# Moving elementwise work between VectorE, ScalarE and GpSimd in the first stage of a hybrid decoder layer, and reordering the opening of its state-space stage

### Which function is being tuned?

```python
h = rmsnorm(x, norm_mix_g);  z = h @ w_in           # 1024 -> 2312, split into the heads' inputs
y_a = sliding_window_sink_attention(aq, ak, av)     # window 128, four query heads
y_b = s5_mixer(su, ...)                             # state-space model, 16 groups of 64 states
qk  = silu(causal_depthwise_conv(concat(cq, ck)))   # four taps
y_c = sigmoid(co) * headnorm(mlstm_chunkwise(qk, cv, ci, cf))   # chunks of 128
y_d = gelu(gu) * (w_s @ layernorm(gelu(gv)) + b_s)  # spatial gating, chunks of 128
x = x + concat(y_a, y_b, y_c, y_d) @ w_out
x = x + hier_moe(rmsnorm(x))                        # 32 experts, two for each token
```

### Which lines change?

In the first stage: the evictions of the transposed x on VectorE are split, the first half ahead of the gates' addition and the second behind it. The output's mLSTM part is multiplied ahead of the attention part. The first tap of the convolution goes from VectorE to ScalarE. Of the GELU's argument, the square goes from GpSimd to ScalarE and the rest, now one operation, to VectorE behind `qk`; the tanh comes later in ScalarE's order. The scaling of x goes from GpSimd to ScalarE, behind `arow` and ahead of `m_high`; GpSimd keeps the root. In the second stage the loads that VectorE and TensorE need first are issued first and three others behind u, the chain of powers no longer waits for any of them, TensorE transposes u without waiting for the coefficients, and ScalarE turns the first quad's levels in two parts between its evictions.

```diff
--- before.py
+++ after.py
@@ -300,7 +300,7 @@
         probs_ready = sem("probs_ready")
         esink_ready = sem("esink_ready")
         pT_ready = sem("pT_ready")
-        gin_ready = sem("gin_ready")
+        gsq_ready, gin_ready = sem("gsq_ready"), sem("gin_ready")
         gth_ready = sem("gth_ready")
         ge_ready = sem("ge_ready")
         var_ready = sem("var_ready")
@@ -310,7 +310,7 @@
         coth_ready = sem("coth_ready")
         hc_ready = sem("hc_ready")
         rs_ready = sem("rs_ready")
-        conv_tail = sem("conv_tail")
+        conv_tail, tap0_ready = sem("conv_tail"), sem("tap0_ready")
         mask_kept = sem("mask_kept")
         hsq_ready = sem("hsq_ready")
         hss_ready = sem("hss_ready")
@@ -389,7 +389,7 @@
         @block.gpsimd
         def _(pool):
             norm_chain = Chain(pool, pool_norm_chain, 1)
-            chain = Chain(pool, pool_mix_chain, 5)
+            chain = Chain(pool, pool_mix_chain, 3)
 
             pool.sem_inc(xn_ready, 2)
             pool.sem_inc(su_out, 16)
@@ -408,16 +408,12 @@
             nc.gpsimd.memset(cn[:], 0.0).then_inc(cn_ready, 1)
             pool.wait_ge(consts_set, 11)
 
-            def normalise(t, j):
+            def root(t):
                 norm_chain.tile(t)
 
                 pool.wait_ge(sq_done, t + 1)
                 norm_chain(nc.gpsimd.tensor_tensor(rs[:], ss[:], eps[:], ALU.add))
                 nc.gpsimd.tensor_tensor(rs[:], rs[:], minus_half[:, 0:1], ALU.pow).then_inc(rs_ready, 1)
-                pool.wait_ge(rs_ready, t + 1)
-                pass_wait(pool, pool_passed)
-                nc.gpsimd.tensor_scalar(xb[:], xb[:], rs[:, 0:1], None, ALU.mult).then_inc(xn_ready, 1)
-
             def slot(t, j, i, projecting, norming):
                 chain.tile(t)
                 zt = z
@@ -428,14 +424,8 @@
                 nc.gpsimd.tensor_copy(va[:, j, :], zt[:, AV:AV + P]).then_inc(va_ready, 1)
                 nc.gpsimd.tensor_copy(v1[:, :, 0:DH], zt[:, CV:CV + GW].rearrange("p (h d) -> p h d", h=HEADS))\
                     .then_inc(v1_ready, 1)
-
-                guv = zt[:, GU:GU + 2 * GW]
-                chain(nc.gpsimd.tensor_tensor(gsq[:], guv, guv, ALU.mult))
-                pass_wait(pool, pool_passed)
-                chain(nc.gpsimd.tensor_scalar(gsq[:], gsq[:], GELU_A, 1.0, ALU.mult, ALU.add))
-                nc.gpsimd.tensor_tensor(gin[:], gsq[:], guv, ALU.mult).then_inc(gin_ready, 1)
                 if norming:
-                    normalise(t + 2, j)
+                    root(t + 2)
 
                 pool.wait_ge(var_ready, t + 1)
                 chain(nc.gpsimd.tensor_tensor(lrs[:], mv[:, 1:2], eps_twice[:], ALU.add))
@@ -452,8 +442,11 @@
                 nc.gpsimd.tensor_tensor(hrs[:], hrs[:], minus_half[:], ALU.pow).then_inc(hrs_ready, 1)
 
             def prologue():
-                normalise(0, 0)
-                normalise(1, 1)
+                for t in range(2):
+                    root(t)
+                    pool.wait_ge(rs_ready, t + 1)
+                    pass_wait(pool, pool_passed)
+                    nc.gpsimd.tensor_scalar(xb[:], xb[:], rs[:, 0:1], None, ALU.mult).then_inc(xn_ready, 1)
                 pool.wait_ge(weights_in, ALL_IN)
 
             run_slots(pool, slot, prologue)
@@ -486,36 +479,42 @@
                 zt = z
                 if projecting:
                     evac_xT(tp)
+
+                bank[2].wait_full(act, t, 0)
+                nc.scalar.activation(qT[:], b[2][:, 0:2 * P].rearrange("p (c n) -> p c n", c=2), ACT.Copy)\
+                    .then_inc(qkT_ready, 1)
                 act.wait_ge(gates_ready, t + 1)
                 nc.scalar.activation(fa[:], gates[:, 4:8], ACT.Abs).then_inc(fa_ready, 1)
                 act.wait_ge(fa_ready, t + 1)
                 nc.scalar.activation(fy[:], fa[:], ACT.Exp, scale=-1.0).then_inc(fy_ready, 1)
-
-                bank[2].wait_full(act, t, 0)
-                nc.scalar.activation(qT[:], b[2][:, 0:2 * P].rearrange("p (c n) -> p c n", c=2), ACT.Copy)\
-                    .then_inc(qkT_ready, 1)
                 nc.scalar.activation(kT[:, j, :], b[2][:, 2 * P:3 * P], ACT.Copy).then_inc(bank[2].free, 1)
 
                 bank[3].wait_full(act, t, 0)
                 act.wait_ge(conv_tail, t + 1)
                 nc.scalar.activation(cx[:, :, 3:P + 3], b[3][:].rearrange("p (c n) -> p c n", c=4), ACT.Copy)\
                     .then_inc(bank[3].free, 1)
-
+                bank[3].wait_free(act, t, 1)
+                act.wait_ge(conv_tail, t + 1)
+                for c in range(4):
+                    nc.scalar.activation(cv[:, c, :], cx[:, c, 0:P], ACT.Copy, scale=conv_w[:, c, 0:1])\
+                        .then_inc(tap0_ready, 1)
+
+                act.wait_ge(mix_ready, t + 1)
+                nc.scalar.activation(gsq[:], zt[:, GU:GU + 2 * GW], ACT.Square, scale=GELU_A ** 0.5)\
+                    .then_inc(gsq_ready, 1)
                 if norming:
                     act.wait_ge(xn_ready, t + 4)
-                    act.wait_ge(mix_ready, t + 1)
                     square(t + 2)
 
-                act.wait_ge(mix_ready, t + 1)
                 nc.scalar.activation(coth[:], zt[:, CO:CO + GW], ACT.Tanh, scale=0.5).then_inc(coth_ready, 1)
-
-                act.wait_ge(gin_ready, t + 1)
-                nc.scalar.activation(gth[:], gin[:], ACT.Tanh, scale=GELU_B).then_inc(gth_ready, 1)
 
                 if projecting:
                     evac_z(tp, 0)
                 bank[4].wait_full(act, t, 0)
                 nc.scalar.activation(arow, b[4][:, P:2 * P], ACT.Copy).then_inc(arow_ready, 1)
+                if norming:
+                    act.wait_ge(rs_ready, t + 3)
+                    nc.scalar.activation(xb[:], xb[:], ACT.Copy, scale=rs[:, 0:1]).then_inc(xn_ready, 1)
                 act.wait_ge(m_row_ready, t + 1)
                 nc.scalar.activation(m_high[:], m_row[:], ACT.Copy).then_inc(m_high_ready, 1)
                 act.wait_ge(m_signed_ready, t + 1)
@@ -534,6 +533,9 @@
                 if projecting:
                     act.wait_ge(va_ready, t + 1)
                     evac_z(tp, 1)
+
+                act.wait_ge(gin_ready, t + 1)
+                nc.scalar.activation(gth[:], gin[:], ACT.Tanh, scale=GELU_B).then_inc(gth_ready, 1)
 
                 act.wait_ge(snmax_ready, t + 1)
                 for h in range(HEADS):
@@ -587,7 +589,7 @@
 
         @block.vector
         def _(dve):
-            chain = Chain(dve, dve_chain, 53)
+            chain = Chain(dve, dve_chain, 50)
 
             for k in bank:
                 dve.sem_inc(k.free, 1)
@@ -597,8 +599,8 @@
             dve.wait_ge(consts_set, 11)
             dve.wait_ge(gain_in, 16)
 
-            def evac_xT(t):
-                for k in range(2):
+            def evac_xT(t, halves=range(2)):
+                for k in halves:
                     bank[k].wait_full(dve, t, 0)
                     dve.wait_ge(xT_hi_ready, t * 2 + (k + 1))
                     nc.vector.tensor_tensor(xT_lo[:, 4 * k:4 * k + 4, :], b[k][:].rearrange("p (k n) -> p k n", k=4),
@@ -607,13 +609,15 @@
             def head(t, j, i, projecting, norming):
                 chain.tile(t)
                 zt = z
+                if projecting:
+                    evac_xT(t + 1, [0])
                 dve.wait_ge(z_ready, (t + 1) * len(ZCHUNKS))
                 nc.vector.tensor_tensor(gates[:], zt[:, GATES:GATES + 8], gate_b[:], ALU.add).then_inc(gates_ready, 1)
+                if projecting:
+                    evac_xT(t + 1, [1])
                 dve.wait_ge(gates_ready, t + 1)
                 chain(nc.vector.tensor_scalar(gates_w[:, :, 0:HEADS], gates[:, 0:4].unsqueeze(1).to_broadcast([P, 4, HEADS]),
                                               1.0, None, ALU.mult))
-                if projecting:
-                    evac_xT(t + 1)
 
                 dve.wait_ge(fy_ready, t + 1)
                 chain(nc.vector.tensor_scalar(fp[:], fy[:], 2.0, None, ALU.add))
@@ -629,13 +633,14 @@
                 nc.vector.scalar_tensor_tensor(nlogf_w[:, :, 0:HEADS], wide(fp), 2.0, wide(fq), ALU.mult, ALU.add)\
                     .then_inc(nlogf_ready, 1)
 
-                bank[3].wait_free(dve, t, 1)
-                posted = [chain.post(nc.vector.tensor_scalar(cv[:, c, :], cx[:, c, 0:P], conv_w[:, c, 0:1], None,
-                                                             ALU.mult)) for c in range(4)]
+                posted = [0] * 4
 
                 def add_tap(tap):
                     for c in range(4):
-                        chain.done(posted[c])
+                        if tap == 1:
+                            dve.wait_ge(tap0_ready, 4 * t + (c + 1))
+                        else:
+                            chain.done(posted[c])
                         posted[c] = chain.post(nc.vector.scalar_tensor_tensor(
                             cv[:, c, :], cx[:, c, tap:tap + P], conv_w[:, c, tap:tap + 1], cv[:, c, :], ALU.mult,
```

(58 more changed lines are left out.)

### What does the profiler show before the change?

The page is one execution under the profiler, slowest core; times in us unless marked ns, Lnnn a source line. Parts: engine busy times, 40 slices in busy tenths (PEclk is TensorE's granted clock), DMA queues, the critical chain, the costliest instruction groups (busy, mean ns, idle before and its releaser), DMA issues. The chain is left out here.

```text
span 3831.1 us, 65667 instructions
## 1 busy us (share of the span) xinstructions
PE 3584.7 (94%) x18643; PEld 2980.3 (78%) x18644; DVE 2308.8 (60%) x4887; ACT 1291.7 (34%) x2937; POOL 1549.9 (40%) x1255
## 2 busy tenths in 40 slices
PE   7999999999996788999967999999999999999998
PEld 6888888888885676888856878888787887878886
DVE  5666766667676764666668365552536566453774
ACT  5444434444343432222213322333233232333332
POOL 2332333323321100000004666665567667675554
PEclk9999999999997798999977999999999999999999
DMA  4010110101101014333326566664657567564664
GB/s 137 28 33 23 33 33 23 33 22 33 33 22 73 18 66 138 131 131 131 131 98 208 172 203 195 191 199 126 193 143 222 175 210 244 160 195 116 205 195 115
DMA packets 176388, 463.64 MB, mean 121 GB/s; under 512 B 18625, under 2 KB 30977, under 8 KB 175745
## 3 DMA queue, kind: packets, MB, share of 16 engines
q1 hardware_dynamic: 145872, 362.84, 28.0%
q0 software_dynamic: 30400, 99.68, 11.0%
HBM read 341.32 MB, written 121.67 MB: 121 GB/s over the span
## 5 line engine op out<-in xcount | busy, mean ns | idle before, releaser
L2160 DVE CAST w_hi<-w_raw 128x2048 fp32r<-128x2048 f32 x192 | 299.6, 1560 | 656.8 <-ACTq L2308 345.8
L2364 PE MATMUL e_bank<-w_hi,e_xT_hi 128*128 x1520 | 615.4, 405 | 40.4 <-DVE w_lo L2162 22.8
L2366 PE MATMUL e_bank<-w_hi,e_xT_lo 128*128 x1520 | 603.6, 397 | 0.0
L2365 PE MATMUL e_bank<-w_lo,e_xT_hi 128*128 x1520 | 603.6, 397 | 0.0
L840 PE MATMUL a_bank<-a_w_hi,a_xT_hi 128*128 128x512 f32 (+1 forms) x1280 | 494.5, 386 | 33.9 <-DVE a_xT_lo L604 29.9
L2162 DVE TENSOR_TENSOR w_lo<-w_raw,w_hi 128x2048 fp32r<-128x2048 f32 x192 | 508.6, 2649 | 6.6
L842 PE MATMUL a_bank<-a_w_hi,a_xT_lo 128*128 128x512 f32 (+1 forms) x1280 | 478.5, 374 | 0.0
L841 PE MATMUL a_bank<-a_w_lo,a_xT_hi 128*128 128x512 f32 (+1 forms) x1280 | 477.5, 373 | 0.0
L2364 PEld LDWEIGHTS e_bank<-w_hi,e_xT_hi 128*128 128x128 f32 x1520 | 288.7, 190 | 117.4 <-issue 54.7
L2224 POOL DMA_INDIRECT x_dram<-ys,icol x95 | 247.9, 2609 | 263.4 <-ACTq L2311 249.3
L2366 PEld LDWEIGHTS e_bank<-w_hi,e_xT_lo 128*128 128x128 f32 x1520 | 288.2, 190 | 68.2
(11 more groups left out here) (416 smaller groups left out, 6760.2 us busy)
## 6 DMA issues: line engine op xcount, KB each, us to landing
w_raw<-in_w_gate SPq DMA_DIRECT2D x64, 1024.0 KB, 5.4
w_raw<-in_w_up SPq DMA_DIRECT2D x64, 1024.0 KB, 6.2
w_raw<-in_w_down SPq DMA_DIRECT2D x64, 1024.0 KB, 5.6
a_x<-in_x SPq DMA_DIRECT2D x32, 512.0 KB, 3.7
m_x<-in_x SPq DMA_DIRECT2D x32, 512.0 KB, 4.6
x_dram<-m_x SPq DMA_DIRECT2D x32, 512.0 KB, 2.6
xn_dram<-m_xn SPq DMA_DIRECT2D x32, 512.0 KB, 3.0
w_raw<-x_dram SPq DMA_DIRECT2D x32, 512.0 KB, 5.4
```

The source lines that it names most:

```text
L2160: V.tensor_copy(w_hi[:, part, :], raw[r][:]).then_inc(w_hi_ready, 1)
L2364: nc.tensor.matmul(out[:], lhs_hi[:, k, :], hi, start=k == 0, stop=False)
L2365: nc.tensor.matmul(out[:], lhs_hi[:, k, :], lo, start=False, stop=False)
L2366: ins = nc.tensor.matmul(out[:], lhs_lo[:, k, :], hi, start=False, stop=k == blocks - 1)
```

### How fast was the old version?

| what | value |
| --- | --- |
| median of three runs | 3836.65 us |
| the profiled execution | 3833.36 us, span 3831.1 us, mean granted TensorE clock 0.968 |
| busy: TensorE / VectorE / ScalarE / GpSimd | 3584.7 / 2308.8 / 1291.7 / 1549.9 us |
| last operation of the first stage (VectorE L786) | 1223.27 us after the span's start |
| first load issued by the second stage | 1227.50 us |

### Faster or slower?

The edit saved 1.1% of the run time.

The changed kernel takes 3792.38 us, the median of four runs (3785.6 to 3795.61), beside 3834.48 us for the kernel before (3828.83 to 3837.73): a ratio of 0.9889 with a 95% interval of 0.987 to 0.9908, 42 us less. The forecast was 3813 us with a range down to 3796 us, so the gain is nearly twice the forecast and outside the range.

A forecast was written before the change was run, and what follows sets the result against it. TensorE was taken to bound the first stage, so only its waits count; 15 + 2 + 5 = 22 us, and a little for second-stage overlap, gave 3813 us, range 3796 to 3829 us.

The forecast's parts named there:

- 15 us for the tiles of the first stage: First stage: TensorE's wait for the first half of xT_lo, 0.88 us a tile, shrinks by 0.5 us in 31 tiles.
- 2 us for its last tile: First stage's last tile: nlogf_w chain and taps some 3 us shorter without GpSimd's big operations, less VectorE's added GELU operation.
- 5 us for the second stage: Second stage: powers no longer wait for loads, coefficients come 4.6 us sooner, 4 to 5 us reach the end.
- a little for overlap in the second stage: Second stage's first quad: a little gain from overlap, added to the 22 us without a size of its own.
- The claim that the wait for qk would stay: First-stage tiles: TensorE's wait of about 0.6 us stays, as VectorE and TensorE both get there sooner.
- What the tap's move is worth: First-stage tiles: losing the first tap brings VectorE to qk half a microsecond sooner, but TensorE comes as much sooner.
- forecast to be free on ScalarE: First-stage tiles: the scaling of x fits into the 1.40 us that ScalarE idles ahead of m_high.
- The forecast's way to a slower kernel: First-stage tiles: scaling waits for GpSimd's root, pushes m_high; TensorE waits 1 us more for qk, 3846 us; slower: chance 0.05.

### Why was the prediction wrong in size?

The direction was right, and so was where TensorE waited in the first stage. The sum was 15 us for the tiles of the first stage, 2 us for its last tile and 5 us for the second stage, 22 us, and a little for overlap in the second stage; the traces show 23.1, 1.7 and 15.5 us.

**The main cause of the outcome** is that three waits of TensorE went or shrank. In the first stage each tile held it 1.03 us before, 0.88 us for the low half of the transposed x (xT_lo) and 0.15 us for qk, the convolved input of the mLSTM part, and 0.23 us after; over 30 tiles the stage is 23.1 us shorter. In the second stage TensorE stood 18.3 us with u already transposed, because ScalarE turned 32 levels and split a block of w_out ahead of the first evictions; that order changed, and with the loads and the earlier chain of powers the stage is 15.5 us shorter. With ScalarE's old order put back alone in the changed kernel, it took 3807.1 us instead of 3792.4 us, and the wait of 18.3 us was back.

**The second stage, 5 us forecast, 15.5 us measured.** This is the step that failed. The 5 us were for the reordered loads and the earlier chain of powers on VectorE, and that much came about: the coefficients came 5.1 us sooner, and with ScalarE's old order kept the stage was, by an estimate at equal clock, 4 us shorter. But the forecast set nothing, beyond a little for overlap, for ScalarE's new order, which the diff also contains, and gave no reason. The chain of that stretch ran on through ScalarE: levels, 9.4 us of turning, 1 us of splitting, and only then the eviction that the first state product needs. The diff takes the last two links out of that chain, and they were worth 11 us by the traces and 15 us by the kernels' medians. The trace of before had the wait, 18.34 us for ScalarE's eviction, 37 us behind the last row that the forecast used. With the second stage changed alone the kernel took 3817.2 us, 17.5 us under the kernel before.

**The tiles, 15 us forecast, 23.1 us measured.** The size for xT_lo was 0.5 us a tile, and its wait fell by 0.65 us, nearly what the single tile of the forecast's timeline said (0.7 us) before it was cut down. The claim that the wait for qk would stay was wrong: its 0.15 us went. The 0.6 us that the forecast gave it was the wait of the weight loads, which run beside the products; those still wait 0.36 us for it. Together 0.80 us, in line with 0.77 us a tile.

**The reason given for the tiles was wrong by more than the number.** The forecast credited the new order of VectorE, and let the moved tap do no more than keep pace. The four kernels of the first stage form a square:

| first stage | old orders | new orders |
| --- | --- | --- |
| work where it was | 1098.9 us | 1098.9 us |
| work moved | 1088.5 us | 1075.8 us |

(The 30 tiles from the first to the 31st store.) The orders alone give nothing, and the kernel with them takes 3833.2 us, the same as before: TensorE starts its projection sooner and then waits 0.75 us for qk, because VectorE was late there by as much. The moves alone give 10.4 us and let the kernel take 3821.9 us, and leave the wait for xT_lo. Both together give 23.1 us. The square is filled in full by one of the moves: new orders and the first tap on ScalarE, with everything else in place, took 1075.2 us for the 30 tiles, and the kernel 3814.8 us. So of the gain in the tiles nothing needs the GELU operations or the scaling of x to have left GpSimd. In the trace of before VectorE reached m_prev (where it takes up TensorE's first small products) at 614.72 us straight from a tap, with no idle time, while TensorE had finished the product that it needs at 613.6 us; in the changed kernel it waits 1.6 us there.

**What the tap's move is worth** was mis-sized too. The forecast had VectorE half a microsecond sooner. The four operations of the first tap took 0.88 us, and their going also put the second tap ahead of GpSimd's scaling of x. Beside that scaling one operation of the second tap took 1.12 us instead of 0.345 us, in 19 of 30 tiles before and in all 30 with the orders alone changed; with the first tap on ScalarE none did. With the new orders and this one move VectorE is just in time, with no idle time ahead of m_prev; the 1.6 us of slack come with the GELU operations' move, as they are there, too, with the scaling of x put back on GpSimd.

**The last tile, 2 us forecast, 1.7 us measured.** TensorE's wait for nlogf_w, the end of the gates' chain on VectorE, fell from 5.92 to 3.86 us, as the GELU operations no longer ran beside that chain; a later wait, for ScalarE's k_tok, grew from 1.60 to 2.21 us. The clock is not in this difference: the tile's attention product took 3.65 us in both traces. It is the one place where their move was seen to count: the tile took 30.6 us with all work moved and the old orders, and 31.9 us with the new orders and only the tap moved.

**The scaling of x** was forecast to be free on ScalarE, and it is; with it back on GpSimd the kernel took 3789.3 us (3786.4 to 3798.1) beside 3792.4 us (3785.6 to 3795.6). The forecast's way to a slower kernel, m_high pushed by the scaling, did not come: the scaling took 1.14 us, m_high started right behind it, 0.1 us after its own input was there, and VectorE had 1.6 us of slack.

What stays open: whether another move would have done in the tap's place was not tried. The traces make it possible for each. With the orders alone changed VectorE lost 0.69 us a tile in the gates' addition (0.85 us instead of 0.16 us) and 0.76 us in one operation of the chain behind it (0.925 us instead of 0.16 us), both beside GpSimd's GELU, and 0.78 us in the held tap beside GpSimd's scaling of x. Each of the two moves would take away at least the 0.75 us that TensorE then waited for qk, by this estimate. So that the scaling is free holds for a kernel whose first tap is already on ScalarE, and no run shows it for the other.

### What carries over to other kernels?

When two engines meet twice in an iteration, the wait that the profile shows at the first meeting may hide that the second engine has no slack at the next one: look for the idle time ahead of its next operation before crediting a reordering, and if there is none, expect the wait to move, as it did here. Where a diff takes a block of work off one engine's path to its first evictions, follow the chain to the first product that really needs them, past the end of the chain of the engine that the diff speaks of. Timing the parts alone and crossed, as in the square above, tells a sum from an interaction, and here showed that one of three moves was enough for all tiles but the last, though not that it was the only one that would do. And where GpSimd's operations hold VectorE's, a changed order also changes which of them meet, so the sum of the stretched operations is to be read again after it.

### What did the runs show of the hardware that was not expected?

**Small VectorE operations stretched by GpSimd's.** In the trace of before, operations of four elements a partition in the nlogf chain, by line with minimum, median and maximum of 16 in ns:

```profile
L621 DVE TENSOR_TENSOR fq<-fy,fp x16: 243/490/1124, 424.5 to 975.7; 128x4 f32<-128x4 f32 x16
...
L623 DVE TENSOR_SCALAR fp<-fq x16: 170/1154/1166, 425.2 to 977.1; 128x4 f32<-128x4 f32 x16
```

and the same two in the changed kernel:

```profile
L625 DVE TENSOR_TENSOR fq<-fy,fp x17: 161/164/164, 419.1 to 992.6; 128x4 f32<-128x4 f32 x17
...
L627 DVE TENSOR_SCALAR fp<-fq x17: 170/170/171, 419.5 to 993.0; 128x4 f32<-128x4 f32 x17
```

In the timeline of before one of them started at 608.65 us and took 1.12 us, to 609.77 us, and GpSimd's product of 512 elements beside it ended at 609.75 us: it was held to the end, not slowed in proportion. The Trainium skill ("SBUF — State Buffer", section "SBUF: two separate sides") describes the port pair that VectorE and GpSimd share as a lock held for a whole instruction. The trace of these operations agrees, with 609.77 us beside 609.75 us. The scaling of x, recorded with about 2.85 to 3.2 us, is less clear. In the trace of before one tap operation was held beside it in 19 of 30 tiles, 1.12 us instead of 0.345 us, and was let go 1.4 to 1.6 us after the scaling's recorded start; the taps behind kept their time although the recorded span went on. So the recorded span of that GpSimd operation is not the time for which it holds VectorE.

**The granted clock differs between executions over the same code.** From the first level product to the store of y TensorE does the same work in every kernel; it took 134.4 us at a clock of 1.00 throughout and 139.0 us with one stretch of 20 us at 0.74. The last tile's attention product took 1.97 us at a granted clock of 1.00 and 3.65 us at 0.50, about the ratio of the two levels, 2.4 and 1.2 GHz; the tile lasted 1.7 us more or less by it. Such steps are as large as some terms of a sum here, so a stage's time is to be compared at equal clock. The runs do not show why the clock fell in one execution and not in another.
